# Bias add and row maximum of an attention unit, each as two VectorE instructions over two heads

## The diff under test

A unit's bias add, one instruction over 4 x 192 columns, becomes two over 2 x 192; so does the maximum. Both adds are issued ahead of both maxima. The maximum now reads one more column per row, which holds the sink, and writes the negated shift straight away, so the small minimum with the negated sink and the wait ahead of it go. ScalarE waits for the first maximum before the first two exponentials and for the second before the other two. The next unit's scores wait for the second add. The two set-up instructions that kept a negated copy of the sinks go as well.

```diff
@@ scores (TensorE)
-            free[3] = free[4] = (sb_d, u + 1)
+            free[3] = free[4] = (sb_d, 2 * u + 2)
@@ exps (ScalarE)
-            e.wait_ge(tt_d.sem, u + 1)
             if u >= 2:
                 e.wait_ge(nm_d.sem, u - 1)
             for w in range(4):
+                if w % 2 == 0:
+                    e.wait_ge(mx_d.sem, 2 * u + 1 + w // 2)
                 ins = e.activation(out=Pe[:, u % 2, w, 0:nk + 1], in_=ssc[:, u % 2, w, ko_:ko_ + nk + 1], func=AF.Exp,
                                    bias=negm[:, u % 2, w:w + 1], accum_out=den[:, u % 2, w:w + 1])
@@ biased (VectorE)
             e.wait_ge(st_mm.sem, u + 1)
-            here = ssc[:, u % 2, :, ko_:ko_ + nk]
-            k = sb_d.on(e.tensor_tensor(out=here.rearrange("p (h a) k -> p h a k", h=2),
-                                        in0=PS[:, 3:5, 0:384].rearrange("p h (a k) -> p h a k" if i >= 16 else "p a (h k) -> p h a k",
-                                                                        k=192)[:, :, :, 0:nk],
-                                        in1=bias[:, 4 * j:4 * j + 4, ko_:ko_ + nk].rearrange("p (h a) k -> p h a k", h=2),
-                                        op=ALU.add))
-            e.wait_ge(sb_d.sem, k)
-            k = mx_d.on(e.tensor_reduce(out=nmx[:, u % 2, :], in_=here, axis=AX.X, op=ALU.max, negate=True))
-            e.wait_ge(mx_d.sem, k)
-            tt_d.on(e.tensor_tensor(out=negm[:, u % 2, :], in0=nmx[:, u % 2, :], in1=nsk[:, 4 * j:4 * j + 4], op=ALU.min))
+            for h in range(2):
+                src = PS[:, 3 + h, 0:384].rearrange("p (a k) -> p a k", k=192) if i >= 16 else PS[:, 3:5, 192 * h:192 * h + 192]
+                sb_d.on(e.tensor_tensor(out=ssc[:, u % 2, 2 * h:2 * h + 2, ko_:ko_ + nk], in0=src[:, :, 0:nk],
+                                        in1=bias[:, 4 * j + 2 * h:4 * j + 2 * h + 2, ko_:ko_ + nk], op=ALU.add))
+            for h in range(2):
+                e.wait_ge(sb_d.sem, 2 * u + 1 + h)
+                mx_d.on(e.tensor_reduce(out=negm[:, u % 2, 2 * h:2 * h + 2], in_=ssc[:, u % 2, 2 * h:2 * h + 2, ko_:ko_ + nk + 1],
+                                        axis=AX.X, op=ALU.max, negate=True))
```

More of the change, by code:

```diff
@@ L340, in build @@
     bt, cb, bga, bgx = cst[:, 0:34], cst[:, 66:74], cst[:, 74:82], cst[:, 82:90]
-    lam0, nsk = cst[:, 90:98], cst[:, 98:106]
+    lam0, sk = cst[:, 90:98], cst[:, 98:106]
     cw = cst[:, 34:66].rearrange("p (c t) -> p c t", c=8)
@@ L353, in build @@
     btq = sb("btq", [128, NBLK], F32)
-    sk = sb("sk", [128, 8], F32)
-    nmx = sb("nmx", [128, 2, 4], F32)
     negm = sb("negm", [128, 2, 4], F32)
@@ L436, in build @@
     kz_d = Sig(nc, "other_heads_zero")
-    sk_d = Sig(nc, "sinks_kept")
     lam_a = Sig(nc, "softplus_act")
@@ L461, in build @@
     mx_d = Sig(nc, "scores_maximum")
-    tt_d = Sig(nc, "scores_shift")
     ex_a = Sig(nc, "scores_exp")
@@ L1104, in prog_dve @@
         e.tensor_scalar(out=bgx, in0=bgx, scalar1=0.5, scalar2=None, op0=ALU.mult)
-        n = sk_d.on(e.tensor_copy(out=sk[:], in_=nsk))
-        e.wait_ge(sk_d.sem, n)
-        e.tensor_scalar(out=nsk, in0=nsk, scalar1=-1.0, scalar2=None, op0=ALU.mult)
         e.memset(convst[:], 0.0)
```

## What the kernel has to compute

```python
z = jnp.einsum('btd,de->bte', x, w_in) + b_in
q, k, v, g_attn, x_lru, g_lru = jnp.split(z, SPLIT_POINTS, axis=-1)
...
s = s * (HEAD_DIM ** -0.5) - slopes[...] * dist[...]        # the bias
s = jnp.where(valid, s, NEG_INF)
m = jnp.maximum(jnp.max(s, axis=-1, keepdims=True), sink)
e = jnp.exp(s - m)
p = e / (jnp.sum(e, axis=-1, keepdims=True) + jnp.exp(sink - m))
o = jnp.einsum('bnhgqk,bnkhd->bnqhgd', p, v)
...
u = jnp.concatenate([o_attn * jax.nn.silu(g_attn), h * jax.nn.silu(g_lru)], axis=-1)
y = _layer_norm(DEEPNORM_ALPHA * x + jnp.einsum('bte,ed->btd', u, w_out), ln_g, ln_b)
```

## Baseline

| | |
|---|---|
| time, median of 3 runs | 930.05 us (926.37 to 1000.02) |
| the profiled execution, slowest core | span 924.4 us; all cores 913.2 to 924.4 us |
| busy over the span | TensorE 840.0 us (91%), VectorE 594.0 us (64%), ScalarE 490.6 us (53%) |
| mixed stage, first pass, 110 to 338 us | 228 us: TensorE busy 209.7, VectorE 186.1, ScalarE 172.7 |
| mixed stage, second pass, 555 to 793 us | 238 us: TensorE busy 217.4, VectorE 200.1, ScalarE 188.0 |
| bias add, 68 instructions | 62.7 us busy, 921 ns mean |
| row maximum, 68 instructions | 62.7 us busy, 922 ns mean |
| minimum with the negated sink, 68 | 164 ns median |
| exponential, 272 instructions | 118.8 us busy; ScalarE idle for the shift 21.9 us in 11 waits |

### Profiler output for the unedited kernel

One profiled execution on the slowest core, in us unless ns is written; L12 is line 12 of the kernel. 1 busy time (PEld: TensorE's weight loads), 2 busy tenths in 40 slices (PEclk: granted clock), 3 DMA queues, 4 the chain that ended last, 5 costly groups with the idle time before them and its releaser, 6 DMA issues.

```text
span 924.4 us, 14809 instructions; the slowest of 8 cores (913.2 to 924.4 us)
## 1 busy us (share of the span) xinstructions
PE 840.0 (91%) x4620; PEld 446.0 (48%) x4620; DVE 594.0 (64%) x1217; ACT 490.6 (53%) x1100; POOL 73.0 (8%) x141
## 2 busy tenths in 40 slices
PE   5789997999999889899999997989999889999994
PEld 1235543444445344344556854655656555544442
DVE  2026475887899851475723578869897988237664
ACT  0065576679778631122254649787977778112111
POOL 9000010001000041000020000000000000000000
PEclk9999998999999899999999999999999998999997
DMA  9996066878866389998586226666856454996522
GB/s 123 164 186 114 1 108 115 137 130 136 141 103 103 58 152 209 263 208 238 189 173 114 47 38 117 103 104 97 111 88 85 69 101 67 163 298 255 197 84 87
DMA packets 99204, 121.92 MB, mean 132 GB/s; under 512 B 75116, under 2 KB 78700, under 8 KB 93240
## 3 DMA queue, kind: packets, MB, share of 16 engines
q0 software_dynamic: 19728, 60.33, 40.9%
q1 hardware_dynamic: 79400, 60.64, 26.3%
HBM read 145.71 MB, written 18.14 MB: 177 GB/s over the span
## 4 chain that ended last, share of the span: by engine, by line
PE 44%; DVE 18%; DMA 17%; issue 10%; ACT 7%; POOL 2%; DVEq 1%; ACTq 0%; SPq 0%; POOLq 0%
PE p_PS L537 20%; PE p_PS L670 16%; DMA s_PTs<-s_P 5%; DMA s_woA<-wouta 5%; DMA s_xT<-xt 4%; DVE s_ssc L1034 3%; PE p_PS L550 3%; DVE s_nmx L1040 2%; DVE s_xc L966 2%; DVE s_P L1064 2%; DMA s_lnb<-lnb 2%; ACT s_Pe L863 2%; PE p_PS L660 1%; DVE s_mm L999 1%; DMA s_wg<-wg 1%
## 5 line engine op out<-in xcount | busy, mean ns | idle before, releaser
L537 PE MATMUL p_PS<-s_xT,s_wb 128*128 128x512 bf16 (+2 forms) x2528 | 473.6, 344 | 3.5 <-ACT s_QT L789 1.4
L537 PEld LDWEIGHTS p_PS<-s_xT,s_wb 128*128 128x128 bf16 x2528 | 249.5, 99 | 195.7 <-issue 12.5
L894 ACT ACTIVATE s_junk<-s_yy,s_lnst 128x2048 bf16<-128x2048 f32 (+1 forms) x17 | 33.2, 1952 | 200.4 <-DVE s_lnst L1194 200.4
L863 ACT ACTIVATE s_Pe<-s_ssc,s_negm 128x193 bf16<-128x193 f32 (+3 forms) x272 | 118.8, 445 | 23.0 <-DVE s_negm L1042 16.2
L670 PE MATMUL p_PS<-s_woA,s_uT 128*128 128x512 bf16 x512 | 119.0, 379 | 3.3 <-DMA s_woA<-wouta 3.3
L670 PE MATMUL p_PS<-s_woB,s_uT 128*128 128x512 bf16 x512 | 118.7, 379 | 2.4 <-DVE s_yy L1179 2.4
L1179 DVE SCALAR_TENSOR_TENSOR s_yy<-s_yy,p_PS 128x512 f32<-128x512 f32 x66 | 43.4, 684 | 78.8 <-DMA s_yy<-xp 46.5
L1208 POOL DMA_DIRECT2D s_wb<-win x62 | 33.2, 546 | 642.1 <-PE p_PS L537 625.8
L670 PEld LDWEIGHTS p_PS<-s_woA,s_uT 128*128 128x128 bf16 x512 | 50.0, 98 | 64.1 <-issue 4.2
L670 PEld LDWEIGHTS p_PS<-s_woB,s_uT 128*128 128x128 bf16 x512 | 50.0, 98 | 62.6 <-issue 3.4
L1064 DVE TENSOR_SCALAR s_P<-s_Pe,s_rinv 128x192 bf16<-128x192 bf16 (+3 forms) x272 | 54.5, 264 | 27.1 <-DMA s_PTs<-s_P 20.4
(11 more groups left out here) (139 smaller groups left out, 806.6 us busy)
## 6 DMA issues: line engine op xcount, KB each, us to landing
s_wb<-win POOLq DMA_DIRECT2D x62, 512.0 KB, 6.2
s_yy<-xp SPq DMA_DIRECT2D x16, 1024.0 KB, 11.8
yp<-s_yy SPq DMA_DIRECT2D x15, 1024.0 KB, 4.4
s_woA<-wouta POOLq DMA_DIRECT2D x8, 1024.0 KB, 14.9
s_xT<-xt POOLq DMA_DIRECT2D x16, 272.0 KB, 64.2
s_xT<-xt POOLq DMA_DIRECT2D x16, 256.0 KB, 18.2
s_woB<-woutb POOLq DMA_DIRECT2D x8, 512.0 KB, 8.9
s_w<-w POOLq DMA_DIRECT2D x16, 128.0 KB, 16.6
```

The costliest lines, as they stand in the source:

```text
L537: ins = e.matmul(PS[:, b, 0:hi - lo], lhsT=wpart(p, i, k), rhs=xT[:, k, lo:hi], start=(k == 0), stop=(k == 15))
L863: ins = e.activation(out=Pe[:, u % 2, w, 0:nk + 1], in_=ssc[:, u % 2, w, ko_:ko_ + nk + 1], func=AF.Exp, bias=negm[:, u % 2, w:w + 1], acc ...
L894: ysq_a.on(e.activation(out=junk[:, 0:w], in_=yy[:, yb, 0:w], func=AF.Square, bias=lnst[:, yb, 5:6], accum_out=lnst[:, yb, 6:7]))
```

## Timing with the edit

Run time went down by 1.2%.

The kernel after the change took 916.32 us (median of 4 runs, 915.14 to 919.05), the kernel before 929.25 us (median of 4 by then). The ratio is 0.9876 with a 95% interval of 0.9846 to 0.9907: 1.24% or 11.5 us less, of 929.25. (It is not the quotient of the medians, since a disturbed execution of the kernel before, 1000.02 us, is left out of the ratio.) The forecast was 922 us, some 7 us less.

A forecast was written before the change was run, and what follows sets the result against it. TensorE's work was taken to set most of the time, with only its idle part to gain; a third of VectorE's 14 to 27 us saving, 5 to 9 us, brings about 929 to 922 us, range 911 to 932.

The forecast's parts named there:

- TensorE's work sets most of the time; the gain is in the idle part.: Where the change acts: TensorE busy 103.7 of 113.0 us; gainable idle some 9 us per stretch, about 39 in four.
- A unit gives back 0.2 to 0.4 us of VectorE.: VectorE, add's start to next instruction: four halves take 1.85 to 2.0 us against 2.23; 14 to 27 us over 68 units.
- The cost of a half: VectorE's add or maximum at half width: a 384-column instruction comes to about 0.55 us.
- the overlap of 0.05 to 0.09 us: On VectorE, instructions that don't wait for the one ahead overlap it, put at 0.05 to 0.09 us.
- the old hold: VectorE before the change: one unit took 2.23 us from the add's start to the next instruction after the minimum.
- A third of it is on the path, 5 to 9 us.: Of the VectorE time saved, a third was taken to shorten the kernel: 5 to 9 us.
- two places where VectorE's lateness reaches TensorE: In the stretch read, TensorE's scores wait 15.8 us for the bias add, ScalarE's exponentials 16.2 us for the shift.
- Exponentials can start up to 0.75 us sooner, mostly inside the gain.: ScalarE: first two rows' shift ready about 1.5 us after the add's start instead of 2.28; mostly inside the 5 to 9 us.
- The banks come free 0.08 us later.: Score banks, emptied by the bias adds, come free about 0.08 us later.
- The other side: Fixed overhead dominates half-width VectorE instructions: four cost 2.5 us a unit, banks free 0.3 us later, some 8 us, giving 937.

The follow-up runs named there:

- two idle instructions: Against the kernel after the change: two VectorE instructions of 288 columns, writing to a tile nobody reads, added behind each unit's maxima; 1.0128 of the kernel before.
- the split alone: Against the kernel before: two adds and two maxima over two rows each; the sink's minimum stays and all four exponentials wait for it; ratio 0.9987.

## Review

### Why the prediction was right in direction and low in size

**The main cause.** A unit holds VectorE's in-order queue for less time (the hold: from the start of its first add to the start of the next instruction that isn't the unit's): 1.86 us in place of 2.29, 29 us over 68 units. With an idle instruction put into each unit so that the hold came back to 2.2 us, five variants of the changed kernel (idle instruction between or behind adds and maxima, exponentials let go early or late, or an idle minimum with its wait) measured 0.9929 to 0.9952 of the kernel before, mean 0.9942, against 0.9876 for the whole change. So 0.36 us of hold per unit is worth about 6.1 us of the 11.5; this half is shown by running it. The hold still differed by 0.07 us (5 us over the units) from the kernel before. With two idle instructions, a hold of 2.57 us, the ratio was 1.0128: near the old hold, 24 us of VectorE's time cost 17 us (0.7 per us), and near the new one 24 us cost 6 us (0.25 per us). At these prices the missing 0.07 us would stand for 1 to 3.5 us of the 5.4 that are left (an estimate). The rest, 2 to 4 us, is about as large as the intervals (2 to 3 us to either side), and its cause stays open.

**"TensorE's work sets most of the time; the gain is in the idle part."** Right for three quarters. TensorE's listed waits fell by 7.5 us (74.9 to 67.4, mean of the cores), while the mean span fell by 10 us. A term that the forecast didn't have makes up nearly all of the difference. TensorE's granted clock fell to half (1.2 GHz) in places behind such waits, and the time lost to it (the share not granted, times the span) went from 18.8 to 16.6 us. In all eleven kernels that were run, span less listed waits less lost clock is 825 to 827 us. So the 10 us are 7.5 us of waits and 2.2 us of clock, by the traces of one execution of each kernel; no run changed the clock alone.

**"A unit gives back 0.2 to 0.4 us of VectorE."** Low by a little: 0.43. The cost of a half was right (0.55 us forecast, 0.55 measured), as was the overlap of 0.05 to 0.09 us (0.07 to 0.09). Too low was the old hold. It was read off one unit, 2.23 us, where the instruction behind the minimum started 0.05 us before that ended; in most units it started 0.01 us behind that end, and the median unit held 2.29 us. The Trainium skill, "VectorE: DVE Perf Modes", section "The TRN2 errata", gives (N + 151) / 0.96 ns for an fp32 tensor_tensor add, measured there at 512 and 2048 columns. As an estimate that makes 957 ns for 768 columns and 557 ns for 384; the trace agrees within 2%, though one input here lies in PSUM: 951 and 549 ns, medians.

**"A third of it is on the path, 5 to 9 us."** This is the term that was missized. Of 29 us the kernel got 11.5, or 0.39, and the share isn't a constant: it was 0.7 just above the old hold and 0.25 between 1.86 and 2.2. The forecast named two places where VectorE's lateness reaches TensorE, the scores and the exponentials. It left out a third: the recurrence. VectorE's convolution feeds a ScalarE cast, which feeds TensorE's gate product. TensorE's wait for that cast fell on every core, from 12 waits to 5 to 7 and from 9.4 to 5.1 us in the mean, more than the wait of the scores for the bias add (17.3 to 14.8 us). Time given back in the attention unit can be collected by whatever comes next in the same queue. But the two places don't go by the hold alike. In the five variants with the hold back at 2.2 us the scores waited 15.5 to 18.8 us, about as before the change, and the cast only 5.5 to 6.5 us; with two idle instructions it was 22.1 and 10.4 us. So most of what the cast gained stayed when the hold was put back, and why it did is open: it fell to 6.8 us with the split alone too, which gained nothing in all.

**"Exponentials can start up to 0.75 us sooner, mostly inside the gain."** The size was right: the shift (the negated row maximum, which the exponentials need) was ready 1.47 us in place of 2.27 us behind the start of the first add, for the first two rows. Its worth was nothing that shows. With all four exponentials of a unit held until the second maximum the kernel measured 0.9874, the same as the whole change. Two kernels with the same instructions in another order, whose shifts were ready at 2.30 and at 1.94 us, measured 0.9944 and 0.9952. ScalarE has its own fixed order and mostly comes to a unit later than its shift. In the kernel before the profiled core waited 9 times for the shift, 16.2 us in all; after, 3 times and 10.2 us. The 6 us that fell there are not on the path: averaged over the cores this wait was 16.5 us before and 10.4 us after, and it rose again to 13.2 us when all exponentials were held until the second maximum, at no cost in time.

**"The banks come free 0.08 us later."** Right: the adds that empty the score banks are done 1.02 us behind their start in place of 0.95, and no cost of it shows.

**The other side.** The forecast's bad case had the fixed parts of four halves eat the gain. For the split it nearly holds: the split alone held VectorE 2.21 us and measured 0.9987. The fold of the sink into the maximum, which takes out a minimum and a wait, measured 0.9918 alone. That the split added 0.4% on top of the fold, with 0.07 us less hold, is inside the two intervals. Still open is why the split alone lay 0.4 to 0.5% above most of the others of the same hold, so the hold is not all that counts. The minimum isn't the reason, since the idle one that waits measured 0.9936. In the traces TensorE waited 75.0 us in all with the split alone and 69.8 to 71.5 us in the five variants, and of this 7.2 against 3.8 to 5.6 us for the transposes by DMA; what makes them late isn't shown.

### What to carry to other kernels

In an engine with an in-order queue, price a short instruction that waits for the one just ahead by the stretch from start to start and not by its own length: here a minimum of 0.16 us, put back with the wait ahead of it, held the engine 0.36 us (2.22 in place of 1.86 us a unit). Fold such an instruction into its neighbour first; splitting a long one in two so that the halves overlap gave little here (0.07 us a unit), as each half pays its fixed part again. Before counting on an earlier release, look whether the engine that waits for it is ever there in time, and test it by delaying the release alone. When adding up what a variant gains, read the granted clock beside the waits.

### What the hardware showed that was not expected

The same 24 us of VectorE's time, spread over 68 units, cost 6 us near the new hold and 17 us near the old one. In the mixed stages (110 to 338 and 555 to 793 us) VectorE was busy 79% of the time with the whole change, 83% before it, and 89% with two idle instructions. In this kernel the price of time on the engine beside the bottleneck rose steeply before that engine was full.

An instruction behind an add or a maximum on VectorE started 0.07 to 0.09 us before the end of the one ahead when it didn't wait for it, and 0.10 to 0.11 us behind the end when it did. A wait for the direct forerunner thus cost about 0.2 us each time. The minimum, which had waited itself, cost more than its 0.16 us in a second way: the instruction behind it mostly started 0.01 us behind its end, and in other units 0.05 to 0.06 us before it. The Trainium skill, "VectorE: DVE Perf Modes", section "The DRAIN you can't avoid", says that the next operation doesn't start until the pipeline is empty, but also that a next one that is not held starts earlier; the overlap of 0.07 to 0.09 us here agrees with the second.

TensorE's granted clock fell to half in a stretch in which TensorE is busy 91% of the time (217.4 of 238 us). Before the change this followed a wait of 1.96 us on all eight cores; after it, only three of eight cores showed it behind the same wait of 2.0 us. Another fall, on six cores before the change behind two waits of 1.1 us and more close together, was on none after it, when the first of the two waits was gone on all cores.
